# Two-block model on one core: each branch's merge moved one stage behind its branch, the next branch's values ahead of it, and the first modulation tiles without a step between them

### Which function is being tuned?

```python
def hybrid_layer(h_res, valid, w_in, ...):
    h = rmsnorm_2(h_res, n_mix_pre)
    proj = jnp.einsum('bld,de->ble', h, w_in)
    (a_b, a_c, a_x, s_z, s_xbc, s_dt, r_q, r_k, r_v, r_g,
     sb_q, sb_k, sb_v, gate_logits) = jnp.split(proj, IN_SPLITS, axis=-1)
    y_a = short_conv_mixer(a_b, a_c, a_x, conv_a, valid)
    y_b = ssd_mixer(s_z, s_xbc, s_dt, ...)
    y_c = retention_mixer(r_q, r_k, r_v, r_g, valid)
    y_d = stick_breaking_mixer(sb_q, sb_k, sb_v, valid)
    branches = jnp.stack([y_a, y_b, y_c, y_d], axis=2).astype(h.dtype)
    up = jnp.einsum('blnw,nwd->blnd', branches, w_branch)
    gates = jax.nn.sigmoid(gate_logits.reshape(b, L, N_BRANCH, D_MODEL))
    merged = jnp.sum(gates * up, axis=2)
    mix = jnp.einsum('bld,de->ble', merged, w_out)
    ...

def retention_mixer(q, k, v, g, valid):
    ...   # y = masked, decayed scores of rotated q and k, times v, per head of 256
    mu = jnp.mean(y, axis=-1, keepdims=True)
    var = jnp.mean(jnp.square(y - mu), axis=-1, keepdims=True)
    y = ((y - mu) * lax.rsqrt(var + EPS)).reshape(b, L, RET_WIDTH)
    return (y * jax.nn.silu(g.astype(f32))).astype(q.dtype)

# first block, per layer
mod = cs @ mod_w[l] + mod_b[l]
h = modulate(rmsnorm(x, norm_mix[l]), sh_m, sc_m)
```

### What does the change do?

Each engine's order becomes ..., `r_q`, `r_k`, `r_v`, `up_b`, `r_g`, `b_v`, `b_kq`, `up_c`, `up_d`. The last five steps of the state-space branch (`head(16)` to `head(20)`) go between the chunks of `r_v`, the roots, scalings and halves of retention between those of `b_v`. Retention's result has buffers of its own (`yr_hi`, and `yr_lo` over the scratch buffer), since the stick-breaking branch now writes `y_hi` and `y_lo` before `up_c` has read retention's; other branch buffers move to make room. The four sums of retention's squares take one side bank each. The first two transposes of `r_v` and `b_v` get waits, as they share side banks with these steps. At the start, the softplus stands behind the root on ScalarE, and its first step on VectorE behind all sixteen modulation tiles.

```diff
--- before.py
+++ after.py
@@ -138,10 +138,11 @@
                Phase(f"dt{l}", "dt", 1, l=l), Phase(f"s_x{l}", "conv_silu", 8, l=l),
                Phase(f"s_bc{l}", "conv_silu", 8, l=l, t0=8), Phase(f"s_z{l}", "act", 8, l=l, **tail),
                Phase(f"r_q{l}", "rotate", 8, l=l, **tail), Phase(f"r_k{l}", "rotate", 8, l=l),
-               Phase(f"up_b{l}", "merge", 16, "HB", l=l, **tail),
-               Phase(f"r_v{l}", "vtok", 8, l=l), Phase(f"r_g{l}", "act", 8, l=l, **tail),
-               Phase(f"up_c{l}", "merge", 16, "HY", l=l, **tail),
+
+               Phase(f"r_v{l}", "vtok", 8, l=l), Phase(f"up_b{l}", "merge", 16, "HB", l=l, **tail),
+               Phase(f"r_g{l}", "act", 8, l=l, **tail),
                Phase(f"b_v{l}", "vtok", 8, l=l), Phase(f"b_kq{l}", "act", 16, l=l),
+               Phase(f"up_c{l}", "merge", 16, "HR", l=l, **tail),
                Phase(f"up_d{l}", "merge_split", 16, "HY", l=l, **tail),
                Phase(f"mix_out{l}", "act", 8, "M", l=l, norm=f"post{l}", lead=4, **tail),
                Phase(f"ffn_up{2 + l}", "glu", 44, l=l, lead=4, raw=44, raw_of=f"fpre{l}", raw_rhs="H", **tail),
@@ -241,6 +242,7 @@
         Hh = place("h_hi", [P, DT8, TOK], F32R)
         Hl = place("h_lo", [P, DT8, TOK], F32R)
         HX = place("h_raw", [P, DT8, TOK], at=hx_at)
+        s8_at = top[0]
         S8 = place("scratch8", [P, DT8, TOK])
         m_at = top[0]
         M = place("merged", [P, DT8, TOK])
@@ -298,13 +300,15 @@
         AB = tiles("acs_rows", [P, 8, TOK], 24)
         SD = tiles("s_dt", [16, 7, TOK], 6.4)
 
-        RSQ, RRT = tiles("r_squares", [P, 8, TOK], 43.2), tiles("r_roots", [P, 4, TOK], 39.2)
+        RSQ, RRT = tiles("r_squares", [P, 8, TOK], 16), tiles("r_roots", [P, 4, TOK], 24)
 
         RQ, RK = tiles("r_q", [P, 8 * TOK], 51.3), tiles("r_k", [P, 8 * TOK], 59.3)
-        RV, RG, RP = tiles("r_v", [P, 3, D], 16), tiles("r_g", [P, 8, TOK], 28), tiles("r_p", [P, 2, PACK], 36)
-
-        BK, BV, BQ = tiles("b_k", [P, 8 * TOK], 16), tiles("b_v", [P, 3, D], 28), tiles("b_q", [P, 8 * TOK], 40)
-        ZS, SA, SS, SW = (tiles(n, [P, 2, PACK], 48 + 4 * i) for i, n in enumerate(("b_z", "b_a", "b_s", "b_w")))
+        RV, RG, RP = tiles("r_v", [P, 3, D], 40), tiles("r_g", [P, 8, TOK], 0), tiles("r_p", [P, 2, PACK], 8)
+
+        YRh, YRl = tiles("yr_hi", [P, DT8, TOK], 32, F32R), place("yr_lo", [P, DT8, TOK], F32R, at=s8_at)
+
+        BK, BV, BQ = tiles("b_k", [P, 8 * TOK], 16), tiles("b_v", [P, 3, D], 40), tiles("b_q", [P, 8 * TOK], 24)
+        ZS, SA, SS, SW = (tiles(n, [P, 2, PACK], 51.5 + 3.25 * i) for i, n in enumerate(("b_z", "b_a", "b_s", "b_w")))
         Mh, Ml = tiles("m_hi", [P, DT8, TOK], 16, F32R), tiles("m_lo", [P, DT8, TOK], 24, F32R)
 
         bank = [ctx.enter_context(nc.psum_tensor(f"stream{i}", [P, 512], F32)) for i in range(BANKS)]
@@ -362,7 +366,7 @@
         raw_buf = {p.raw_of: p.raw_rhs for p in ph if p.raw}
 
         rhs_of = {"H": (Hh, Hl), "XC": (XC,), "HX": (HX,), "F": (Fh, Fl), "Y": (Yh, Yl), "M": (Mh, Ml),
-                  "RA": (RAh, RAl), "RB": (RBh, RBl), "B": (YBh, YBl)}
+                  "RA": (RAh, RAl), "RB": (RBh, RBl), "B": (YBh, YBl), "R": (YRh, YRl)}
         ident = CS[:, CCOL["ident"]:CCOL["ident"] + P]
         suffix = CS[:, CCOL["suffix"]:CCOL["suffix"] + P]
         incl = CS[:, CCOL["incl"]:CCOL["incl"] + PACK]
@@ -566,6 +570,12 @@
                 else:
                     pe.wait_ge(bank_free[s], p.use[t] + 1)
                 pe.wait_ge(sig["copied"], p.base["copied"] + t + 1)
+                if p.name.startswith("r_v") and t < 2:
+
+                    pe.wait_ge(side["y_taken"], 8 * p.l + 7 + t)
+                if p.name.startswith("b_v") and t < 2:
+
+                    pe.wait_ge(side["y_rstd"], 8 * p.l + 5 + t)
                 keys = KEYS if p.T == TOK else KEYS[:2]
                 for i, (q, n) in enumerate(keys):
                     last = pe.transpose(b[0:n, i * P:(i + 1) * P], CO[:, s, q:q + n], ident)
@@ -710,8 +720,8 @@
                 run(f"s_z{l}", beside=lambda c: front(c - 3) if c >= 3 else None)
                 run(f"r_q{l}", beside=lambda c: head(c))
                 run(f"r_k{l}", beside=lambda c: head(8 + c))
-                run(f"up_b{l}", (side["side_lo"], 8 + 24 * l),
-                    beside=lambda t: head(16 + t // 2) if t in (0, 2, 4) else None)
+                run(f"r_v{l}", beside=lambda c: head(16 + c) if c <= 2 else None)
+                run(f"up_b{l}", (side["side_lo"], 8 + 24 * l))
 
             def retention(l):
                 pe.wait_ge(sig["mixed"], by[f"r_k{l}"].end["mixed"])
@@ -735,8 +745,8 @@
                 def sum_head(h):
                     pe.wait_ge(side["y_sq"], 8 * l + 4 + h + 1)
                     if h >= 2:
-                        pe.wait_ge(side["y_rstd"], 8 * l + 4 + h - 1)
-                    pe.matmul(B[h % 2][:, 0:TOK], ONES[:, :], RSQ[:, 2 * h, :], start=True, stop=True).then_inc(side["y_sum"], 1)
+                        pe.wait_ge(side["ret_copy"], 8 * l + h + 5)
+                    pe.matmul(B[h][:, 0:TOK], ONES[:, :], RSQ[:, 2 * h, :], start=True, stop=True).then_inc(side["y_sum"], 1)
 
                 def beside(c):
                     if c in (0, 2, 4, 5):
@@ -748,7 +758,7 @@
                         sum_head(1)
 
                 run(f"r_g{l}", beside=beside)
-                run(f"up_c{l}", (side["side_lo"], 16 + 24 * l), beside=lambda t: sum_head(2 + t // 2) if t in (0, 2) else None)
+                run(f"b_v{l}", beside=lambda c: sum_head(2 + c) if c < 2 else None)
 
             def stick_breaking(l):
                 p = by[f"b_kq{l}"]
@@ -790,7 +800,8 @@
                         outputs(i - 2)
 
                 run(p.name, beside=lambda c: head(c // 2 - 1) if c >= 2 and c % 2 == 0 else None)
-                run(f"up_d{l}", (side["side_lo"], 24 + 24 * l), beside=lambda t: head(7 + t // 2) if t in (0, 2, 4) else None)
+                run(f"up_c{l}", (side["side_lo"], 16 + 24 * l), beside=lambda t: head(7 + t // 2) if t in (0, 2, 4) else None)
+                run(f"up_d{l}", (side["side_lo"], 24 + 24 * l))
 
             def run(name, ready=None, beside=None, inside=None):
                 p = by[name]
@@ -864,9 +875,7 @@
                 run(f"s_x{l}")
                 run(f"s_bc{l}")
                 state_space(l)
-                run(f"r_v{l}")
                 retention(l)
-                run(f"b_v{l}")
                 stick_breaking(l)
                 run(f"mix_out{l}", lows(f"up_d{l}"))
                 run(f"ffn_up{2 + l}")
@@ -941,8 +950,10 @@
                     act.activation(CO[:, s, 0:p.T], CI[:, s, 3:3 + p.T], ACT.Identity, bias=col(SM, shift_col[p.name] + t))\
                         .then_inc(sig["gated"], 1)
                 elif p.kind == "vtok":
-                    if t == 0:
-                        act.wait_ge(merged, 16 * p.l + (8 if p.name.startswith("r_v") else 16))
+                    if t == 0 and p.name.startswith("r_v"):
+                        act.wait_ge(sig["mixed"], by[f"r_k{p.l}"].end["mixed"])
+                    elif t == 0:
+                        act.wait_ge(merged, 16 * p.l + 8)
                     act.wait_ge(chunk_done, done)
                     act.wait_ge(sig["copied"], p.base["copied"] + t + 1)
                     act.copy(CO[:, s, 0:p.T], bank[s][:, 0:p.T]).then_inc(bank_free[s], 1)
@@ -1230,8 +1241,7 @@
                 log_exp()
                 run(f"r_q{l}", beside=lambda c: head(c))
                 run(f"r_k{l}", beside=lambda c: head(8 + c))
-                for i in range(16, 21):
-                    head(i)
+                run(f"r_v{l}", beside=lambda c: head(16 + c) if c <= 4 else None)
 
             def halves(before, hi, t):
                 for k in (t, t + 1):
@@ -1247,9 +1257,14 @@
 
                 run(f"r_g{l}", beside=lambda c: take((2, 4, 5, 6).index(c)) if c in (2, 4, 5, 6) else None)
                 log_exp()
-                for h in range(4):
-                    inverse_root(B[h % 2][:, 0:TOK], RRT[:, h, :], 1.0 / 256, side["y_sum"], 8 * l + 4 + h + 1, side["y_rstd"])
-                    halves(16 * l + 8, Yh, 2 * h)
+
+                def behind(c):
+                    if c < 4:
+                        inverse_root(B[c][:, 0:TOK], RRT[:, c, :], 1.0 / 256, side["y_sum"], 8 * l + 4 + c + 1, side["y_rstd"])
+                    if 1 <= c <= 4:
+                        halves(16 * l + 8, YRh, 2 * c - 2)
+
+                run(f"b_v{l}", beside=behind)
 
             def stick_breaking(l):
                 log_exp()
@@ -1285,8 +1300,6 @@
             for h in range(8):
                 act.wait_ge(side["bias_sum"], h + 1)
                 act.copy(RW[:, h, 0:SEQ], B[1 + h % 3][:, 0:SEQ]).then_inc(side["bias_row"], 1)
-            act.wait_ge(const_ready, 2)
-            softplus(SM[:, SPT:SPT + LT], SM[:, SPW:SPW + 10], SM[:, SPW + 20:SPW + 30], SM[:, SPW + 10:SPW + 20], 1)
             act.wait_ge(loaded["x"], 16)
```

(52 more changed lines are left out.)

### What does the profiler show before the change?

The page is one execution under the profiler, slowest core; times in us unless marked ns, Lnnn a source line. Parts: engine busy times, 40 slices in busy tenths (PEclk is TensorE's granted clock), DMA queues, the critical chain, the costliest instruction groups (busy, mean ns, idle before and its releaser), DMA issues.

```text
span 2272.4 us, 40774 instructions
## 1 busy us (share of the span) xinstructions
PE 2206.9 (97%) x17052; PEld 2142.5 (94%) x17052; DVE 1541.7 (68%) x2543; ACT 1168.2 (51%) x1930; POOL 20.4 (1%) x27
## 2 busy tenths in 40 slices
PE   7999999899999999999999999999999999999998
PEld 5889998899999999999999999999999999999998
DVE  6858995775568688665555765586878655567663
ACT  3635444554444567445455644444766454656443
POOL 0000000000000000000000100000000000001000
PEclk9999999999999999999999999999999999999999
DMA  9859995356655555444534555556654535354653
GB/s 368 323 175 350 368 391 197 135 191 224 191 174 168 180 184 160 150 139 149 150 111 151 164 175 162 164 172 186 195 170 149 165 121 174 121 155 154 186 177 118
DMA packets 123189, 428.18 MB, mean 188 GB/s; under 512 B 14528, under 2 KB 18816, under 8 KB 122368
## 3 DMA queue, kind: packets, MB, share of 16 engines
q1 hardware_dynamic: 123008, 425.58, 57.7%
HBM read 422.87 MB, written 2.66 MB: 187 GB/s over the span
## 4 chain that ended last, share of the span: by engine, by line
PE 86%; DVE 7%; ACT 4%; DMA 2%; issue 1%; SPq 0%; POOL 0%; DVEq 0%; ACTq 0%
PE stream L495 25%; PE stream L497 25%; PE stream L496 25%; PE stream L501 6%; DVE w_lo L396 2%; DMA raw<-in_ffn_up 2%; PE side L635 2%; PE side L642 1%; DVE mod_raw L1372 1%; ACT w_hi L888 1%; DVE mod_raw_first L1372 1%; PE side L694 1%; PE side L772 1%; ACT L1069 1%; PE side L571 0%
## 5 line engine op out<-in xcount | busy, mean ns | idle before, releaser
L495 PE MATMUL stream<-h_hi,w_hi 128*128 128x272 f32 (+1 forms) x3344 | 965.4, 289 | 8.7 <-DVE conv_out L1563 5.0
L497 PE MATMUL stream<-h_hi,w_lo 128*128 128x272 f32 (+1 forms) x3344 | 954.3, 285 | 0.0
L496 PE MATMUL stream<-h_lo,w_hi 128*128 128x272 f32 (+1 forms) x3344 | 951.9, 285 | 0.0
L396 DVE TENSOR_TENSOR w_lo<-raw,w_hi 128x1024 fp32r<-128x1024 f32 (+1 forms) x642 | 770.8, 1207 | 170.3 <-ACT w_hi L888 168.0
L888 ACT CAST w_hi<-raw 128x1024 fp32r<-128x1024 f32 (+1 forms) x642 | 655.4, 1037 | 262.9 <-DMA raw<-in_ffn_down 90.2
L495 PEld LDWEIGHTS stream<-h_hi,w_hi 128*128 128x128 f32 x3344 | 630.4, 189 | 15.6 <-issue 7.1
L497 PEld LDWEIGHTS stream<-h_hi,w_lo 128*128 128x128 f32 x3344 | 630.6, 189 | 0.0
L496 PEld LDWEIGHTS stream<-h_lo,w_hi 128*128 128x128 f32 x3344 | 629.5, 188 | 0.6
L495 PE MATMUL stream<-f_hi,w_hi 128*128 128x256 f32 (+1 forms) x704 | 199.0, 283 | 0.0
L497 PE MATMUL stream<-f_hi,w_lo 128*128 128x256 f32 (+1 forms) x704 | 198.6, 282 | 0.0
L496 PE MATMUL stream<-f_lo,w_hi 128*128 128x256 f32 (+1 forms) x704 | 198.1, 281 | 0.0
(11 more groups left out here) (320 smaller groups left out, 2843.0 us busy)
## 6 DMA issues: line engine op xcount, KB each, us to landing
raw<-in_ffn_up SPq DMA_DIRECT2D x176, 512.0 KB, 4.3
mod_raw<-in_mod_w SPq DMA_DIRECT2D x96, 512.0 KB, 5.2
raw<-in_ffn_down SPq DMA_DIRECT2D x64, 512.0 KB, 4.3
raw<-in_a_cx SPq DMA_DIRECT2D x32, 512.0 KB, 3.7
raw<-in_up_a SPq DMA_DIRECT2D x32, 512.0 KB, 3.5
raw<-in_up_b SPq DMA_DIRECT2D x32, 512.0 KB, 3.5
raw<-in_up_c SPq DMA_DIRECT2D x32, 512.0 KB, 3.5
raw<-in_b_kq SPq DMA_DIRECT2D x32, 512.0 KB, 3.5
```

What stands on the lines that cost most here:

```text
L396: eng.tensor_tensor(w_lo[:, x.slot, 0:x.kb * P], raw[:, x.slot, 0:x.kb * P], w_hi[:, x.slot, 0:x.kb * P].bitcast(F32), ALU.subtract).then_ ...
L495: pe.matmul(ps, w_hi[:, x.slot, W], rhs[0][:, k, off:off + n], start=first, stop=False)
L496: pe.matmul(ps, w_hi[:, x.slot, W], rhs[1][:, k, off:off + n], start=False, stop=False)
L497: return pe.matmul(ps, w_lo[:, x.slot, W], rhs[0][:, k, off:off + n], start=False, stop=last)
```

### How long did it take before?

| | |
|---|---|
| median of 3 runs | 2278.27 us (2276.96 to 2279.3) |
| the profiled execution's own time | 2274.23 us |
| its span | 2272.4 us |
| TensorE matmul busy | 2206.9 us (97%) |
| TensorE weight load busy | 2142.5 us (94%) |
| VectorE busy | 1541.7 us (68%) |
| ScalarE busy | 1168.2 us (51%) |
| chain that ended last | TensorE 86%, VectorE 7%, ScalarE 4%, DMA 2%, issue 1% |
| mean granted TensorE clock | 0.996 |
| DMA | mean 188 GB/s; 368 and 323 GB/s in the first two of 40 slices |

### What was predicted before the run?

TensorE was taken to bound the kernel where the change acts, with only its gaps to win; 9.3 + 1.7 + 1.5 - 2 = 10.5 us less gave 2267.8 us, range 2262.5 to 2273.0, to hold 8 times in 10.

### Did it help?

About level: a run takes 0.28% less time than it did.

The changed kernel takes 2269.28 us (median of 16 runs, 2264.56 to 2276.34), against 2277.11 us before (16 runs on the same chips, 2273.87 to 2281.12). The ratio is 0.9972 with a 95% interval of 0.9965 to 0.9979: 6.4 us less, between 4.8 and 8.0; the medians themselves are 7.8 us apart. The profiled execution is one of the slower of its kind, 2273.83 us, and its span of 2272.0 us differs by 0.4 us from the one before; so the sections of the span tell more than its length.

A forecast was written before the change was run, and what follows sets the result against it.

The forecast's parts named there:

- The gaps at the head of the merges: At the merges' heads, TensorE's waits for the first gate's sigmoid total 10.5 us; 9.3 us counted as gone.
- The clock behind these gaps: Two merge windows at granted clock 0.96 cost 1.6 to 1.8 us each; half counted as won, 1.7 us.
- New waits in the value phases: VectorE, nearly full in the value phase, may make TensorE wait for a sum or transpose's bank: about 2 us lost, both layers.
- The start: At the kernel's start, transfers bind once the softplus moves; TensorE starts near 31.8 instead of 33.2 us, 1.5 us won.
- The strongest way to the other side: VectorE falls behind in both layers' value phases: 19 us lost against 12.5 won, ending near 2284 us; no separate chance given.

### Why was the prediction right, and where it was off?

The direction and the range held: 2267.8 us was forecast, and 2269.28 measured, 6.4 us less by the ratio where 10.5 were summed up. But only one of the four terms came out at its size. With what the trace of the changed kernel shows for each, the sum is 9.1 + 3.4 - 8.3 + 0 = 4.2 us; why the runs gained some 2 us more than that is not shown, and single executions scatter by more (2264.56 to 2276.34 us). The range, 10.5 us wide, held the measured time although the terms were off.

**The gaps at the head of the merges (forecast 9.3 us): right.** TensorE's wait for the first gate's sigmoid at the merges fell from 10.5 to 1.4 us in the traces. ScalarE's order before shows why it was there. Timeline of ScalarE in the kernel before, at the head of the first `up_b`:

```profile
920.92 0.49 ACT L1092 ACTIVATE s_roots<-side,small 128x272 f32<-128x272 f32 x1 [2.77 <-PE side L702]
921.44 0.43 ACT L1093 ACTIVATE s_roots<-s_roots 128x272 f32<-128x272 f32 x1
922.45 0.83 ACT L1239 CAST yb_hi<-scratch 128x272 fp32r<-128x272 f32 x2 [0.57 <-DVE scratch L1801]
923.30 1.28 ACT L1069 ACT_TABLE_LOAD   x1
924.59 0.40 ACT L991 ACTIVATE conv_in<-stream 128x272 f32<-128x272 f32 x1
```

The last root, two halves and a table load stood ahead of the first sigmoid. The Trainium skill gives about 1283 ns for the load itself (ScalarE: Activation LUTs, "What ACT_TABLE_LOAD costs"), and the trace agrees with 1.28 us. With the steps moved, `up_b` runs 48.00 busy us of 48.

**The clock behind these gaps (forecast 1.7 us, two windows counted half): right in kind, and missed in its other half.** Both lowered windows are gone from the merges, which is 3.4 us. But the same price is paid at the new waits, once in each layer: granted clock 0.95 over the 32 and 33 us of `r_v`, 1.7 us each. The step that failed is that the new waits were given a length and no clock.

**New waits in the value phases (forecast 2 us, from a nearly full VectorE): the main miss.** They cost 8.3 us, 4.9 of waiting and 3.4 of clock. The load was read about right: some 5 us more on a VectorE busy 24.2 of 30 us were forecast, and in `r_v`'s own bounds it went from 21.3 busy us to 28.2. VectorE is what TensorE waits for, as forecast, but the load alone doesn't make the wait. Timelines of VectorE, ScalarE and TensorE in the changed kernel, around the third chunk of `r_v`, which TensorE ended at about 925.4 us:

```profile
919.19 2.35 DVE L400 TENSOR_TENSOR w_lo<-raw,w_hi 128x1024 fp32r<-128x1024 f32 x2
921.70 0.91 DVE L1844 MEMSET r_v<- 128x1024 f32 x1 [0.16 <-issue]
922.65 0.79 DVE L1374 TENSOR_TENSOR yb_lo<-scratch,yb_hi 128x272 fp32r<-128x272 f32 x2
923.36 1.22 DVE L400 TENSOR_TENSOR w_lo<-raw,w_hi 128x1024 fp32r<-128x1024 f32 x1
924.49 0.27 DVE L1596 COPY r_v<-side 16x128 f32<-16x128 f32 x1
924.69 0.40 DVE L1597 COPY r_v<-side 128x256 f32<-128x256 f32 x1
925.03 0.47 DVE L1798 SCALAR_TENSOR_TENSOR scratch<-s_xs,params,side 128x272 f32<-128x272 f32 x1
925.53 0.73 DVE L1804 TENSOR_TENSOR scratch<-scratch,s_z 128x544 f32<-128x544 f32 x1
926.98 0.44 DVE L1808 TENSOR_TENSOR s_squares<-s_squares 128x272 f32<-128x272 f32 x1 [0.72 <-ACT s_squares L1231]
...
926.29 0.66 ACT L1231 ACTIVATE s_squares<-scratch 128x544 f32<-128x544 f32 x1 [2.86 <-DVE scratch L1804]
...
921.90 0.49 PE L581 MATMUL side<-consts,conv_out 128*128 128x128 f32 x3
927.48 0.72 PE L712 MATMUL side<-s_squares,ones 128*128 128x272 f32 x2 [2.07 <-DVE s_squares L1808]
```

The row of TensorE at 927.48 us is its sum of the state-space branch's fourth group of squares. VectorE goes from one step to the next with hardly a gap until 926.26 us: low halves of weights, the clear of `r_v`, halves of the branch, copies of the values, and only then the last head and the gate, on which ScalarE's squares, the addition and TensorE's sum hang. From TensorE's transposes (921.90) to its sum (927.48) it is 5.6 us, and the order gives TensorE one chunk to do in it, about 3 us. The chain proper, from the last head's product taken (925.03) to the sum, is 2.45 us of that; the rest is what stood ahead of it in VectorE's order. So the failed step is that a load for the phase was priced, and not the distance between two of TensorE's own steps. With this sum, and the root and scalings behind it, one chunk later, and all the same work in the same phase (VectorE busy 27.8 of its 29 us), the waits there fell from 4.9 to 1.0 us, the clock stayed at 1.00 and the kernel took 2260.57 us, 0.9941 (0.9928 to 0.9953) of before.

**The start (forecast 1.5 us): not found in the time.** TensorE did start at 31.82 us, where 31.8 was forecast, but that was a coincidence: it was its own filler matmuls and sums of squares behind the arrival of x (22.12 us) that held it, and the last modulation tile was reduced at 30.53 us; the transfers ran at 418 to 426 GB/s from 22 to 30 us, faster than the 368 GB/s that was counted. Then the lead was lost: VectorE waited 13.2 us instead of 8.0 for the ring of later modulation tiles, TensorE twice for the recurrent layer's result (1.3 us), and the first matmul behind that layer came at 161.28 us, 1.6 us later than before. With the start changed alone the ratio was 1.0000 (0.9992 to 1.0009), which doesn't exclude 1.5 us either. The weak step is that a lead at the first matmul was booked as a lead at the end, over a stretch where the DMA engines are busy 0.84 to 0.91 of the time (33 to 120 us).

**The main cause of the measured outcome** is that the moved steps free the heads of `up_c`, and free those of `up_b` only to put a wait of the same price into `r_v`. With `up_b` and the state-space branch's last steps put back in their old order and everything else changed, the kernel took 2269.73 us, ratio 0.9977 (0.9968 to 0.9986), which can't be told from the whole change (0.9972, 0.9965 to 0.9979). The traces say the same: from the first of `up_b` and `r_v` to `mix_out`, both layers together, TensorE takes 638.9 us before, 632.5 with the retention half alone, 633.8 with the whole change, and 626.5 with the whole change and the sum one chunk later. At `up_c` the gaps of 1.6 and 2.2 us and one stretch of lowered clock (1.7 us) are gone. The retention half thus carries the 6.4 us within the measurement, and the other half had some 7 us in it that the placement of one sum withheld: 3.9 of 4.9 us of waits, and 3.4 us of clock.

The strongest way to the other side named in the forecast was VectorE falling behind in both value phases of both layers, 3 us of wait and 1.7 us of clock each. That came true in `r_v` (2.1 and 2.8 us and 1.7 each), by the order of the steps more than by their sum; in `b_v`, where retention's roots and scalings went, no new wait came of it: 0.7 us in each layer for `b_v`'s values, as before.

That the lowered clock follows the idle time is shown in part. In the traces of the kernel before, the changed one and the two experiments that left part of the change out there are ten gaps of 2.1 to 2.8 us at `up_b`, `up_c` and `r_v`, and the clock fell behind eight of them; it fell behind neither of the two of 1.6 us, and behind none under 1 us there in any trace. With 1.9 us of matmuls put into the waits of `r_v` in the changed kernel the clock stayed at 1.00 there. Elsewhere the link is looser. At 454 to 462 us four of the six traces have a gap of 2.1 to 2.3 us, and the clock fell behind one of them; and it fell at 389 us in the changed kernel and at 392 us with the filled wait, where the waits are of 0.9 us. Windows of the changed kernel around these two places, the second with a gap of 2.2 us:

```profile
386.00:398.00 12.00, 10.28 (x71) 9.75 (x70) 6.84 (x13) 4.09 (x6) 0.00 (x0) 0.86 0.48 145
452.00:466.00 14.00, 11.75 (x88) 11.06 (x87) 9.82 (x18) 6.53 (x14) 0.00 (x0) 1.00 0.26 77
```

So single runs differ by it: the clock's mean was 0.996 to 0.999 in runs of the changed kernel between 2276.34 and 2264.56 us. The Trainium skill (TensorE: Matmul & The Clock Gate, "Part 1: The HAM clock gate") says that the clock gate passes half or full rate, 1.2 or 2.4 GHz, by how busy the engine has been lately. The trace agrees on the two rates: in the kernel before, the matmuls from 927.8 us on, behind the gap that ended at 926.5, start 0.23 us apart for a while, and the others 0.13.

### What carries over to other kernels?

Small steps laid between the chunks of a saturated engine cost nothing only if the slowest chain between two of that engine's own steps fits into the chunks between them. Count it over all engines, with what stands ahead of it in their order, here 5.6 us against a chunk of about 3; the busy time of the phase doesn't show it, as VectorE had 28 us of work in it with 4.9 us of waits and with 1.0. One chunk more of distance was worth some 7 us, as much as the whole change had brought. A lead won at the start of a stretch that is bound by transfers should not be booked before the trace shows it at the stretch's end.

### What did the runs show of the hardware that had not been expected?

- Idle gaps of TensorE of 2.1 to 2.8 us at the merges and value phases, in a stretch otherwise full, were followed by the lower of its two clocks in eight of ten cases, at 1.7 us each; so a gap of 2 us mostly cost nearly twice its length. At 454 to 462 us it was one case of four. Window of the changed kernel at `r_v`, behind its gap of 2.1 us, with a mean granted clock of 0.72 over 4 us:

```profile
927.00:931.00 4.00, 3.52 (x18) 3.38 (x19) 3.92 (x6) 1.17 (x2) 0.00 (x0) 0.72 0.29 111
```

- With the fourth sum one chunk later no such gap is left in the second block; the mean granted clock was 0.999 in the trace and in three of the five runs (2259.23 to 2261.86 us), and 0.997 in the slowest (2265.41 us).
- Leads of 1.0 to 2.4 us at TensorE's first streamed matmul became, in five traces, anything between 1.8 us earlier and 1.6 us later at the first matmul behind the recurrent layer.
